# RWKV-7 inverse levels on four quarters of TensorE's array, with the transposed inverse in the opposite half of the partitions until the solve

## The chip, the cores and the metric

The kernel runs on one core of a Trainium2 chip. It is one program for five engines (TensorE, VectorE, ScalarE, GpSimd, SyncE), written by hand with semaphores between them. The metric is the device time of one launch in microseconds (us), as the median of several runs.

In the rows below, PE is TensorE's matmul, PEld its weight load, DVE is VectorE, ACT is ScalarE, POOL is GpSimd, and SP is SyncE, which issues the DMAs.

## The reference, cut to what matters

A two-layer decoder trunk on 256 tokens of width 1024, all in float32. Layer 0 projects the tokens into a Mamba-2 group and an RWKV-7 group (16 heads of 64 each), joins both outputs in one projection, and ends in a mixture of experts. Layer 1 is sliding-window attention and a second mixture of experts. The change touches the RWKV-7 group alone. Its reference is a recurrence over time, per head with state `s` (64x64):

```
def step(s, inp):
    r_t, w_t, k_t, v_t, a_t, b_t = inp
    sa = einsum("bhvk,bhk->bhv", s, a_t)
    s = s * w_t[:, :, None, :] + sa[..., None] * b_t[:, :, None, :] + v_t[..., None] * k_t[:, :, None, :]
    return s, einsum("bhvk,bhk->bhv", s, r_t)
```

## The kernel before, in words

The program goes in stages: input projections and the Mamba-2 group (to about 258 us), the RWKV-7 recurrence (to 394 us), output projection, router, experts of layer 0, attention, experts of layer 1. The experts' weights come from memory in blocks of 2 MB and are used once.

The recurrence is turned into matrix work over chunks of 128 tokens. Inside a chunk the terms `sa` solve a unit lower triangular system with a 128x128 matrix per head and chunk (`lower`, kept in `bar`). The kernel builds the inverse of the two 64x64 diagonal blocks by doubling. `X` holds the inverse so far and `XT` its transpose. Level `n` of `levels` (five levels, n = 0 to 4) takes the inverse from blocks of 2 << n to blocks of 4 << n:

1. TensorE multiplies `lower` with `X` (L912, "lx"), ScalarE copies the needed blocks to `TX` (L1443).
2. TensorE multiplies `XT` with `TX` (L932, the new blocks of `X`) and `TX` with `XT` (L936, the same blocks transposed), both into one bank of PSUM.
3. VectorE copies the new blocks into `X` and then into `XT` under a mask (L1860, two instructions).

`last_level` (L947, L956) then makes the 64x64 block that joins the two halves, and `solve` (L966 to L1035) applies the inverse.

Heads are worked on in pairs of tiles. A tile is 128 channels, so two heads; `w` = 0 or 1 is the tile in the pair, and `pair` runs over 0 to 3. Each of `X`, `XT` and `TX` of one `w` is 128 partitions by 4 blocks of 64: the block number `m` is (chunk, head), and the upper and lower 64 partitions (`top` and `low`, together `halfs`) hold the two 64-token halves of a chunk. So every product of a level is 64x64 by 64x64. Before the change all of them have their weights, their moving data and their output in the same half. They therefore use two of the four 64x64 quarters of the array: rows top to columns top, and rows low to columns low. Per level and `w` there are 8 products for lx, 8 at L932 and 8 at L936. A float32 product is two weight loads and two matmul instructions in the trace, so these are 16 of each.

The order on each engine is the order of the code. Between lx and the second products of levels 0, 1 and 2, TensorE does other work of the same pair: `bonus_sums`, `tokens`, `kar_scores`. On VectorE `prepare` for the next pair follows the copies of levels 0 to 3. On ScalarE `take_tokens`, `take_keys` and `decays` follow the copies to `TX`. On GpSimd `mask_keys`, `decayed_keys` and the copy `XE` (L625) run beside it all. Semaphores: `x_level` counts VectorE's copies of L1853 and L1860, `lx_taken` ScalarE's copies to `TX`, `xlx` the second products, `kar_raw` ScalarE's copies of the key scores, `solved` the finished tiles.

Of the kernel before, what the change touches and what calls it, by code (L numbers as in the profile page):

```python
# [5 lines left out]
P = 128  # L6
# [22 lines left out]
HD = 64  # L29
# [69 lines left out]
def trunk(nc, a, out):  # L99
    with ExitStack() as ctx:  # L100
# [110 lines left out]
        XE = [rb.take(NT * 2, HD) for _ in range(2)]  # L211
        TX = [rb.take(NT * 2, HD) for _ in range(4)][0:2]
        tok = [rb.take(4, P) for _ in range(2)]
# [263 lines left out]
        def _(pool):  # L477
# [135 lines left out]
            for pair in range(KD // 2):  # L613
                more = pair < KD // 2 - 1
                if more:
                    reset_inverse(pair + 1)
                mask_keys(pair, 0)
                if more:
                    decayed_keys(2 * pair + 2)
                mask_keys(pair, 1)  # L620
                pool.drain()
                for w in range(2):

                    pool.wait_ge(S("x_level"), pair * 22 + 18 + 2 * w + 2)
                    pool.tensor_copy(XE[w][HD:P], XT[2 * (pair % 2) + w][HD:P]).then_inc(S("xe_low"), 1)  # L625
                pool.drain()
                if more:
                    decayed_keys(2 * pair + 3)
# [3 lines left out]
        def _(pe):  # L632
# [228 lines left out]
            def turn_inverse(pair, w):  # L861
# [4 lines left out]
                for m in range(4):  # L866
                    for q in halfs:
                        i = pe.matmul(ps[q, 3 + 4 * w, m * HD:(m + 1) * HD], xt[q, m, :], ident[q, q], start=True,
                                      stop=True, skip_group_check=True)
                i.then_inc(S("x_turned"), 1)  # L870
# [29 lines left out]
            def levels(pair):  # L900

                for n in range(5):
                    for w in range(2):
# [19 lines left out]
                    for w in range(2):  # L923
# [4 lines left out]
                        elif pair:  # L928
                            pe.wait_ge(S("solved"), 2 * (pair - 1) + w + 1)
                        for m in range(4):  # L930
                            for q in halfs:
                                pe.matmul(ps[q, 4 * w + 2, m * HD:(m + 1) * HD], xt[q, m, :], TX[w][q, m, :],  # L932
                                          start=True, stop=True, skip_group_check=True)
                        for m in range(4):
                            for q in halfs:
                                i = pe.matmul(ps[q, 4 * w + 2, (4 + m) * HD:(5 + m) * HD], TX[w][q, m, :], xt[q, m, :],  # L936
                                              start=True, stop=True, skip_group_check=True)
                        i.then_inc(S("xlx"), 1)

            def last_level(pair):  # L940

                for w in range(2):
                    lower = bar[2 * (pair % 2) + w]
                    pe.wait_ge(S("x_level"), pair * 22 + 18 + 2 * w + 1)
                    for m in range(4):
                        c, hh = m // 2, m % 2
                        i = pe.matmul(ps[low, 4 * w + 1, m * HD:(m + 1) * HD], lower[top, hh, c, 0, low],  # L947
                                      X[w][top, m, :], start=True, stop=True, skip_group_check=True)
# [3 lines left out]
                for w in range(2):  # L952
                    pe.wait_ge(S("x_level"), pair * 22 + 18 + 2 * w + 2)
                    pe.wait_ge(S("lx_taken"), pair * 12 + 10 + w + 1)
                    for m in range(4):
                        i = pe.matmul(ps[top, 4 * w + 2, m * HD:(m + 1) * HD], TX[w][low, m, :],  # L956
                                      XT[2 * (pair % 2) + w][low, m, :], start=True, stop=True, skip_group_check=True)
                    i.then_inc(S("xe_out"), 1)

            def solve(pair):  # L960
# [3 lines left out]
                def corrections(w, c, bank):  # L964

                    xt = XT[2 * (pair % 2) + w]  # L966
                    for hh in range(2):
                        pe.matmul(ps[top, bank, hh * HD:(hh + 1) * HD], xt[top, 2 * c + hh, :], rhs[w][top, hh, c, :],
                                  start=True, stop=True, skip_group_check=True)
# [364 lines left out]
        def _(act):  # L1334
# [103 lines left out]
            for pair in range(KD // 2):  # L1438
# [22 lines left out]
                for w in range(2):  # L1461
                    act.wait_ge(S("lx"), pair * 12 + 10 + w + 1)
                    act.activation(TX[w][HD:P].rearrange("p m t -> p (m t)"), ps[HD:P, 4 * w + 1, 0:4 * HD],
                                   ACT.Copy).then_inc(S("lx_taken"), 1)
# [116 lines left out]
        def _(dve):  # L1581
# [258 lines left out]
            def set_pairs(pair, w):  # L1840
# [3 lines left out]
                for hh in range(2):  # L1844
                    for half in range(2):
                        q = slice(HD * half, HD * half + HD)
                        i = dve.copy_predicated(XT[n].rearrange("p (c h) t -> p h c t", h=2)[q, hh],
                                                bc(halves[q, 10:11, :].bitcast(I32), NT, HD), bar[n][q, hh, :, 0, q])
# [6 lines left out]
            def take_level(pair, n, w):  # L1855
# [3 lines left out]
                for side, dst in enumerate((X[w], XT[2 * (pair % 2) + w])):  # L1859
# [346 lines left out]
```

## Time and profile before

| | |
|---|---|
| median of 3 runs | 1524.2 us (1523.07 to 1528.0) |
| profiled execution | 1523.96 us |
| its span | 1522.2 us |
| TensorE busy | 1129.3 us (74%) |
| VectorE busy | 369.6 us (24%) |
| ScalarE busy | 204.1 us (13%) |
| GpSimd busy | 61.7 us (4%) |
| moved by DMA | 452.79 MB, mean 297 GB/s |

The span is the time from the first to the last instruction in the trace; the execution's own time is 1.8 us longer. Busy time is the union of an engine's instructions. A matmul of this trace lasts longer than the time until the next one can start, since matmuls are pipelined, so what TensorE spends on a group is read from the starts, or from the chain of waits, and not from the sum of durations.

### The profile page before, as it was taken

The page shows a single profiled execution, that of the slowest core. Times are in us where ns is not written, and L with a number is a line of the kernel's source. Part 1 is how long each engine was busy: PE and PEld are TensorE (multiplying, and loading weights), DVE is VectorE, ACT ScalarE, POOL GpSimd, SP SyncE. Part 2 cuts the span into 40 slices and gives each one's busy share as a digit, 9 for nine tenths or more (in the row PEclk, how much of TensorE's full clock was granted, in tenths as well). Part 3 has the DMA queues.
Part 4 walks back from the last instruction along what each step waited for, and adds up shares of the span by engine and source line. Part 5 has one row for each costly group of instructions (what it writes and reads, how often), then busy time and mean ns, then how long its engine had stood idle before and what let it go on. Part 6 is the DMA issues. An engine that isn't in the chain of part 4 may idle for free.

```text
span 1522.2 us, 19966 instructions
## 1 busy us (share of the span) xinstructions
PE 1129.3 (74%) x8584; PEld 654.0 (43%) x8584; DVE 369.6 (24%) x975; ACT 204.1 (13%) x473; POOL 61.7 (4%) x178
## 2 busy tenths in 40 slices
PE   7799997999999565565565678989855655656655
PEld 6687886888645121221221225765312212212211
DVE  1254678654224100100100101152201001001001
ACT  2024121333102000000000002253000000000000
POOL 6000002222000000000000000000000000000000
PEclk9899998999999787887788789999977877887878
DMA  6642321001268999999999999322899999999996
GB/s 152 193 139 84 111 84 56 3 3 58 112 270 329 429 427 428 427 428 427 428 428 428 427 415 357 143 117 111 348 428 428 427 428 427 428 429 426 428 427 261
DMA packets 88212, 452.79 MB, mean 297 GB/s; under 512 B 18317, under 2 KB 50231, under 8 KB 66615
## 3 DMA queue, kind: packets, MB, share of 16 engines
q1 hardware_dynamic: 88119, 451.44, 73.2%
q8 instruction: 72, 1.18, 0.3%
q14 instruction: 21, 0.17, 0.0%
HBM read 450.37 MB, written 1.05 MB: 297 GB/s over the span
## 4 chain that ended last, share of the span: by engine, by line
PE 48%; DMA 42%; SPq 4%; DVE 3%; issue 1%; ACT 1%; DVEq 1%; ACTq 0%
DMA arena<-in_moe_w_gate 15%; DMA arena<-in_moe_w_down 15%; DMA arena<-in_moe_w_up 11%; PE ps L1151 9%; PE ps L661 7%; PE ps L709 5%; PE ps L832 4%; PE ps L1185 4%; PE ps L1162 2%; PE ps L822 2%; SPq L320 2%; PE ps L912 1%; SPq L397 1%; PE ps L932 1%; PE ps L936 1%
## 5 line engine op out<-in xcount | busy, mean ns | idle before, releaser
L1151 PE MATMUL ps<-arena 128*32 128x512 f32 x1792 | 256.1, 735 | 241.5 <-DMA arena<-in_moe_w_gate 145.6
L1151 PEld LDWEIGHTS ps<-arena 128*32 128x32 f32 x1792 | 70.5, 132 | 426.0 <-issue 426.0
L1185 PE MATMUL ps<-arena 128*32 128x512 f32 x896 | 129.8, 744 | 87.9 <-DMA arena<-in_moe_w_down 87.9
L661 PE MATMUL ps<-arena 128*128 128x256 f32 x576 | 128.8, 386 | 11.9 <-DMA arena<-in_e_w_in 9.9
L2102 DVE TENSOR_TENSOR arena<-arena,ps 128x512 f32<-128x512 f32 x16 | 11.0, 688 | 511.2 <-PE ps L1151 502.0
L661 PEld LDWEIGHTS ps<-arena 128*128 128x128 f32 x576 | 110.8, 193 | 28.6 <-DMA arena<-in_e_w_in 10.3
L1185 PEld LDWEIGHTS ps<-arena 128*32 128x32 f32 x896 | 35.9, 133 | 172.4 <-issue 172.4
L709 PE MATMUL ps<-arena 128*128 128x256 f32 x416 | 95.1, 386 | 0.7 <-ACT arena L1390 0.7
L709 PEld LDWEIGHTS ps<-arena 128*128 128x128 f32 x416 | 79.9, 194 | 14.6 <-issue 2.7
L2107 DVE COPY arena<-ps 128x512 f32<-128x512 f32 x16 | 11.1, 692 | 246.9 <-PE ps L1185 219.2
L1074 PEld LDWEIGHTS ps<-arena 128*128 128x128 f32 x512 | 59.3, 194 | 14.0 <-issue 14.0
L1113 PE MATMUL ps<-arena 128*128 128x512 f32 x128 | 61.1, 621 | 1.8 <-DVE arena L2107 1.8
L1074 PE MATMUL ps<-arena 128*128 128x128 f32 x512 | 62.0, 280 | 0.4 <-DVE arena L2046 0.4
L832 PE MATMUL ps<-arena 128*128 128x512 f32 x128 | 56.0, 593 | 0.0
L1508 ACT ACTIVATE arena<-ps 128x512 f32<-128x512 f32 x16 | 9.6, 598 | 344.1 <-PE ps L1151 315.0
L1510 ACT ACTIVATE arena<-ps 128x512 f32<-128x512 f32 x16 | 9.6, 597 | 339.8 <-PE ps L1174 339.8
L1113 PEld LDWEIGHTS ps<-arena 128*128 128x128 f32 x128 | 23.8, 196 | 40.8 <-issue 40.8
L832 PEld LDWEIGHTS ps<-arena 128*128 128x128 f32 x128 | 24.0, 190 | 28.3 <-issue 28.2
L1516 ACT ACTIVATE arena<-ps 128x512 f32<-128x512 f32 x16 | 9.6, 597 | 182.0 <-PE ps L1185 160.9
L2063 DVE TENSOR_TENSOR arena<-ps,gains 128x512 f32<-128x512 f32 x32 | 22.1, 692 | 38.4 <-PE ps L1074 38.4
L1860 DVE COPY_PREDICATED arena<-halves,ps 128x128 f32<-128x128 int32 x80 | 21.6, 328 | 35.1 <-PE ps L936 35.1
L1162 PE MATMUL ps<-arena 128*32 128x512 f32 x256 | 27.9, 593 | 0.0
(355 smaller groups left out, 1223.6 us busy)
## 6 DMA issues: line engine op xcount, KB each, us to landing
arena<-in_moe_w_gate SPq DMA_DIRECT2D x64, 2048.0 KB, 21.7
arena<-in_moe_w_up SPq DMA_DIRECT2D x64, 2048.0 KB, 20.4
arena<-in_moe_w_down SPq DMA_DIRECT2D x64, 2048.0 KB, 20.4
arena<-in_e_w_in SPq DMA_DIRECT2D x25, 1024.0 KB, 5.5
arena<-in_e_w_out SPq DMA_DIRECT2D x4, 2048.0 KB, 8.4
arena<-in_o_w_in SPq DMA_DIRECT2D x6, 1024.0 KB, 13.4
arena<-in_o_w_out SPq DMA_DIRECT2D x2, 2048.0 KB, 10.0
h<-in_x SPq DMA_DIRECT2D x2, 512.0 KB, 4.0
```

The lines of the kernel that those rows point to most:

```text
L320: sp.dma_start(dst, src, allow_slow_non_contiguous=True).then_inc(S(loaded), 16)
L661: i = pe.matmul(ps[:, b, 0:T], w[:, s, k, half * P:(half + 1) * P], x[:, k, :], start=(k == 0), stop=(k == KD - 1))
L709: i = pe.matmul(ps[:, n % 2, 0:T], ring[:, q % RING, k, n % 2 * P:(n % 2 + 1) * P], hnT[:, k, :], start=(k == 0), stop=(k == KD - 1))
L822: i = pe.matmul(ps[:, 2 * t + cols, :], src[:, j, t * P:(t + 1) * P], w[:, j, cols * BANK:(cols + 1) * BANK], start=False, stop=(j == KD / ...
L832: i = pe.matmul(ps[:, 2 * t + cols, :], src[:, j, t * P:(t + 1) * P], w[:, j, cols * BANK:(cols + 1) * BANK], start=(first and j == 0), st ...
L1074: i = pe.matmul(ps[:, bank, k * P:(k + 1) * P], hf[:, t, (4 * part + k) * P:(4 * part + k + 1) * P], sel[:, t, :], start=(t == 0), stop=(t ...
L1113: i = pe.matmul(ps[:, 2 * t + half, :], gT[:, t, :], ys[:, half * BANK:(half + 1) * BANK], start=first, stop=last, skip_group_check=True)
L1151: strips_together(kind, block, lambda q, k, half, w, start, stop: pe.matmul(ps[32 * q:32 * q + 32, 4 + kind, :], xg[:, k, q * SLOTS:(q + 1 ...
L1162: i = pe.matmul(ps[32 * q:32 * q + 32, 4 + kind, :], xg[:, 2 * j + kk2, q * SLOTS:(q + 1) * SLOTS], w_up[place][:, q, kk2, :], start=(j == ...
L1185: strips_together(2, block, lambda q, k, half, w, start, stop: pe.matmul(ps[32 * q:32 * q + 32, 6 + half, :], hidT[:, k, q * SLOTS:(q + 1) ...
L1860: dve.copy_predicated(dst.rearrange("p m (b r t) -> p m b r t", r=2, t=2 << n)[:, :, :, side, :], bc(half_blocks(halves[:, 5 * side + n, : ...
L2063: tt(xg[:, q, :], ps[:, 6 + part, :].rearrange("p (k s) -> p k s", k=4), bc(gains[:, 2 * l + 1, q].unsqueeze(2), 4, P), ALU.mult).then_inc ...
```

## The change

Three things change together.

`XT` is kept in the opposite half of the partitions: the transposed inverse of the top 64 tokens lies in the low partitions, and the other way round. lx now reads weights and data in one half and writes the other half of PSUM, so `TX` lies in the opposite half as well. The second products of both kinds then read the opposite half; one kind writes back to its own half and the other stays in the opposite half. So the second products of one `w` use all four quarters of the array. They are issued alternately, and no longer the eight of one kind and then the eight of the other.

The two kinds go to two banks of PSUM: the new blocks of `X` to bank 4w + 2 as before, the transposed ones to bank 4w + 1 in levels 0 to 2, which lx writes too, and to bank 4w in levels 3 and 4. For this lx of levels 1, 2 and 3 waits for VectorE's second copy (`XT`) of the level before, where it waited for the first (`X`). The second products of level 3 wait for `kar_raw` as well.

The solve needs the transposed inverse in its own half. GpSimd makes that copy (`XA`), in addition to `XE`, which now crosses halves. `turn_inverse`, `set_pairs` and `last_level` follow the new places, with as many instructions as before.

```
-        TX = [rb.take(NT * 2, HD) for _ in range(4)][0:2]
+        TX = [rb.take(NT * 2, HD) for _ in range(2)]
+        XA = [rb.take(NT * 2, HD) for _ in range(2)]
...
                     pool.wait_ge(S("x_level"), pair * 22 + 18 + 2 * w + 2)
-                    pool.tensor_copy(XE[w][HD:P], XT[2 * (pair % 2) + w][HD:P]).then_inc(S("xe_low"), 1)
+                    pool.tensor_copy(XA[w][0:HD], XT[2 * (pair % 2) + w][HD:P])
+                    pool.tensor_copy(XE[w][HD:P], XT[2 * (pair % 2) + w][0:HD]).then_inc(S("xe_low"), 1)
...
-                            pe.wait_ge(S("x_level"), pair * 22 + 2 + 4 * (n - 1) + 2 * w + 1)
+                            pe.wait_ge(S("x_level"), pair * 22 + 2 + 4 * (n - 1) + 2 * w + (2 if n < 4 else 1))
                         for m in range(4):
                             c, hh = m // 2, m % 2
-                            for q in halfs:
-                                i = pe.matmul(ps[q, 4 * w + 1, m * HD:(m + 1) * HD], lower[q, hh, c, 0, q],
+                            for q, other in (halfs, halfs[::-1]):
+                                i = pe.matmul(ps[other, 4 * w + 1, m * HD:(m + 1) * HD], lower[q, hh, c, 0, q],
                                               X[w][q, m, :], start=True, stop=True, skip_group_check=True)
...
+                        if n == 3:
+                            pe.wait_ge(S("kar_raw"), 2 * pair + 1)
                         for m in range(4):
-                            for q in halfs:
-                                pe.matmul(ps[q, 4 * w + 2, m * HD:(m + 1) * HD], xt[q, m, :], TX[w][q, m, :],
+                            for q, other in (halfs, halfs[::-1]):
+                                pe.matmul(ps[q, 4 * w + 2, m * HD:(m + 1) * HD], xt[other, m, :], TX[w][other, m, :],
                                           start=True, stop=True, skip_group_check=True)
-                        for m in range(4):
-                            for q in halfs:
-                                i = pe.matmul(ps[q, 4 * w + 2, (4 + m) * HD:(5 + m) * HD], TX[w][q, m, :], xt[q, m, :],
-                                              start=True, stop=True, skip_group_check=True)
+                                i = pe.matmul(ps[other, 4 * w + (n < 3), (4 + m) * HD:(5 + m) * HD],
+                                              TX[w][other, m, :], xt[other, m, :], start=True, stop=True,
+                                              skip_group_check=True)
...
-                        i = pe.matmul(ps[low, 4 * w + 1, m * HD:(m + 1) * HD], lower[top, hh, c, 0, low],
+                        i = pe.matmul(ps[top, 4 * w + 1, m * HD:(m + 1) * HD], lower[top, hh, c, 0, low],
...
-                        ps[:, 4 * w + 2, side * 4 * HD:(side + 1) * 4 * HD].rearrange(
+                        ps[:, 4 * w + (2 if side == 0 else n < 3), side * 4 * HD:(side + 1) * 4 * HD].rearrange(
```

On TensorE, from lx to the second products of the first `w` at level 3 of the first pair. Before:

```order
L912 MATMUL ps<-arena 64x64 [waits x_level]
L912 MATMUL ps<-arena 64x64 x7
L912 MATMUL ps<-arena 64x64 [waits x_level]
L912 MATMUL ps<-arena 64x64 x7
L932 MATMUL ps<-arena 64x64 [waits x_level,lx_taken]
L932 MATMUL ps<-arena 64x64 x7
L936 MATMUL ps<-arena 64x64 x8
```

In the changed program at the same place (L914 is lx, L936 and L938 are the two kinds of second product):

```order
L914 MATMUL ps<-arena 64x64 [waits x_level]
L914 MATMUL ps<-arena 64x64 x7
L914 MATMUL ps<-arena 64x64 [waits x_level]
L914 MATMUL ps<-arena 64x64 x7
L936 MATMUL ps<-arena 64x64 [waits kar_raw,x_level,lx_taken]
L938 MATMUL ps<-arena 64x64
```

The last two rows then go on alternating, to eight of each kind, so the number of products stays the same and their order becomes one of each kind in turn. `kar_raw` is waited for at this level alone.

On GpSimd, between the mask of the second tile's key scores and the keys of the next pair. Before:

```order
L602 AFFINE_SELECT arena<-arena 128x1024 [waits kar_raw]
L625 COPY arena<-arena 64x256 [waits x_level] x2
L592 TENSOR_TENSOR arena<-arena 128x256 [waits projected,decay_exp]
L593 TENSOR_TENSOR arena<-arena 128x256
L596 TENSOR_TENSOR arena<-arena 128x256 [waits kk_ready]
```

In the changed program (L626 writes `XA`, L627 writes `XE`):

```order
L603 AFFINE_SELECT arena<-arena 128x1024 [waits kar_raw]
L626 COPY arena<-arena 64x256 [waits x_level]
L627 COPY arena<-arena 64x256
L626 COPY arena<-arena 64x256 [waits x_level]
L627 COPY arena<-arena 64x256
L593 TENSOR_TENSOR arena<-arena 128x256 [waits projected,decay_exp]
L594 TENSOR_TENSOR arena<-arena 128x256
L597 TENSOR_TENSOR arena<-arena 128x256 [waits kk_ready]
```

The two copies have become four, and the three instructions that make the keys of the next pair stand behind them.

## Rows read from the trace of the kernel before

**Rows 1.** The page: the chain that ended last, share of the span by engine.
```profile
PE 48%; DMA 42%; SPq 4%; DVE 3%; issue 1%; ACT 1%; DVEq 1%; ACTq 0%
```

**Rows 2.** Stretches: us; busy (x) of PE, PEld, DVE, ACT, POOL; clock, DMA, GB/s.
```profile
250.00:262.00 12.00, 7.45 (x64) 5.84 (x65) 9.99 (x21) 0.00 (x0) 1.31 (x4) 0.78 0.49 176
296.70:329.90 33.20, 33.01 (x702) 29.17 (x700) 20.59 (x71) 11.98 (x37) 8.53 (x12) 1.00 0.01 3
```

**Rows 3.** Chain of waits, 300 to 317 us: start us, us, what.
```profile
301.93 0.68 PE ps L912 x16
...
311.51 0.47 PE ps L932 x16
...
316.38 0.31 DVE arena L1860
...
316.73 0.68 PE ps L947 x8
```

**Rows 4.** Timeline of the second pair: start us, us, instruction [idle before <-releaser].
```profile
299.30 0.54 PEld L932 LDWEIGHTS ps<-arena 64*64 64x64 f32 x16 [0.16 <-issue]
...
300.50 0.73 DVE L1860 COPY_PREDICATED arena<-halves,ps 128x128 f32<-128x128 int32 x2 [0.77 <-PE ps L936]
...
304.19 0.54 PEld L932 LDWEIGHTS ps<-arena 64*64 64x64 f32 x16 [0.33 <-issue]
...
306.32 0.49 DVE L1860 COPY_PREDICATED arena<-halves,ps 128x128 f32<-128x128 int32 x2 [0.44 <-PE ps L936]
...
308.35 0.54 PEld L932 LDWEIGHTS ps<-arena 64*64 64x64 f32 x16 [0.33 <-issue]
...
310.21 1.16 PEld L912 LDWEIGHTS ps<-arena 64*64 64x64 f32 x32
...
310.88 1.35 DVE L1732 SCALAR_TENSOR_TENSOR arena<-arena,par 128x256 f32<-128x256 f32 x2
...
311.29 0.55 PEld L932 LDWEIGHTS ps<-arena 64*64 64x64 f32 x16
...
312.49 0.50 DVE L1860 COPY_PREDICATED arena<-halves,ps 128x128 f32<-128x128 int32 x2 [0.26 <-PE ps L936]
...
314.24 0.55 PEld L932 LDWEIGHTS ps<-arena 64*64 64x64 f32 x16
...
316.94 0.40 POOL L625 COPY arena<-arena 64x256 f32<-64x256 f32 x1 [0.54 <-DVE arena L1860]
...
317.33 0.73 PEld L857 LDWEIGHTS ps<-arena 64*128 64x128 f32 x8
...
319.36 0.73 POOL L596 TENSOR_TENSOR arena<-arena 128x256 f32<-128x256 f32 x1
...
321.40 0.73 PEld L857 LDWEIGHTS ps<-arena 64*128 64x128 f32 x8
```

**Rows 5.** Timeline of TensorE's matmuls at the end of the levels.
```profile
315.94 0.27 PE L947 MATMUL ps<-arena 64*64 64x64 f32 x1
315.99 0.28 PE L936 MATMUL ps<-arena 64*64 64x64 f32 x3
316.05 0.22 PE L947 MATMUL ps<-arena 64*64 64x64 f32 x1
316.05 0.27 PE L936 MATMUL ps<-arena 64*64 64x64 f32 x2
316.11 0.22 PE L947 MATMUL ps<-arena 64*64 64x64 f32 x1
316.11 0.22 PE L936 MATMUL ps<-arena 64*64 64x64 f32 x1
```

**Rows 6.** Chain of waits, 394 to 532 us.
```profile
416.11 27.47 PE ps L832 x64
...
477.16 13.91 PE ps L1162 x128
```

**Rows 7.** SyncE's queue, 200 to 600 us: whom it waited for: us, times, longest.
```profile
SPq L399 <- PE ps L832: 35.0, 1, 35.0
```

More of the change, by code:

```diff
@@ L866, in turn_inverse @@
                 for m in range(4):
-                    for q in halfs:
-                        i = pe.matmul(ps[q, 3 + 4 * w, m * HD:(m + 1) * HD], xt[q, m, :], ident[q, q], start=True,
-                                      stop=True, skip_group_check=True)
+                    for q, other in (halfs, halfs[::-1]):
+                        i = pe.matmul(ps[q, 3 + 4 * w, m * HD:(m + 1) * HD], xt[other, m, :], ident[other, other],
+                                      start=True, stop=True, skip_group_check=True)
                 i.then_inc(S("x_turned"), 1)
@@ L929, in levels @@
                             pe.wait_ge(S("solved"), 2 * (pair - 1) + w + 1)
+                        if n == 3:
+                            pe.wait_ge(S("kar_raw"), 2 * pair + 1)
                         for m in range(4):
-                            for q in halfs:
-                                pe.matmul(ps[q, 4 * w + 2, m * HD:(m + 1) * HD], xt[q, m, :], TX[w][q, m, :],
+                            for q, other in (halfs, halfs[::-1]):
+                                pe.matmul(ps[q, 4 * w + 2, m * HD:(m + 1) * HD], xt[other, m, :], TX[w][other, m, :],
                                           start=True, stop=True, skip_group_check=True)
-                        for m in range(4):
-                            for q in halfs:
-                                i = pe.matmul(ps[q, 4 * w + 2, (4 + m) * HD:(5 + m) * HD], TX[w][q, m, :], xt[q, m, :],
-                                              start=True, stop=True, skip_group_check=True)
+                                i = pe.matmul(ps[other, 4 * w + (n < 3), (4 + m) * HD:(5 + m) * HD],
+                                              TX[w][other, m, :], xt[other, m, :], start=True, stop=True,
+                                              skip_group_check=True)
                         i.then_inc(S("xlx"), 1)
@@ L955, in last_level @@
                     for m in range(4):
-                        i = pe.matmul(ps[top, 4 * w + 2, m * HD:(m + 1) * HD], TX[w][low, m, :],
-                                      XT[2 * (pair % 2) + w][low, m, :], start=True, stop=True, skip_group_check=True)
+                        i = pe.matmul(ps[top, 4 * w + 2, m * HD:(m + 1) * HD], TX[w][top, m, :],
+                                      XT[2 * (pair % 2) + w][top, m, :], start=True, stop=True, skip_group_check=True)
                     i.then_inc(S("xe_out"), 1)
@@ L964, in corrections @@
                 def corrections(w, c, bank):
-                    xt = XT[2 * (pair % 2) + w]
                     for hh in range(2):
-                        pe.matmul(ps[top, bank, hh * HD:(hh + 1) * HD], xt[top, 2 * c + hh, :], rhs[w][top, hh, c, :],
+                        pe.matmul(ps[top, bank, hh * HD:(hh + 1) * HD], XA[w][top, 2 * c + hh, :], rhs[w][top, hh, c, :],
                                   start=True, stop=True, skip_group_check=True)
@@ L1462, in _ @@
                     act.wait_ge(S("lx"), pair * 12 + 10 + w + 1)
-                    act.activation(TX[w][HD:P].rearrange("p m t -> p (m t)"), ps[HD:P, 4 * w + 1, 0:4 * HD],
+                    act.activation(TX[w][0:HD].rearrange("p m t -> p (m t)"), ps[0:HD, 4 * w + 1, 0:4 * HD],
                                    ACT.Copy).then_inc(S("lx_taken"), 1)
@@ L1845, in set_pairs @@
                     for half in range(2):
-                        q = slice(HD * half, HD * half + HD)
-                        i = dve.copy_predicated(XT[n].rearrange("p (c h) t -> p h c t", h=2)[q, hh],
+                        q, other = (slice(HD * x, HD * x + HD) for x in (half, 1 - half))
+                        i = dve.copy_predicated(XT[n].rearrange("p (c h) t -> p h c t", h=2)[other, hh],
                                                 bc(halves[q, 10:11, :].bitcast(I32), NT, HD), bar[n][q, hh, :, 0, q])
```

## The prediction

> **What bounds the kernel now.** I read the chain of waits first. By engine it is TensorE 48% and DMA 42% [rows 1]. The change lies in the RWKV-7 recurrence (262 to 394 us), so the question is what ends last there. In the second pair TensorE is busy 33.01 of 33.20 us at a granted clock of 1.00, while VectorE is busy 20.59 us, ScalarE 11.98, GpSimd 8.53 and DMA 1% [rows 2]. The chain goes from one TensorE group to the next: L912, then L932 with 0.47 us for the eight products of one `w` [rows 3], then as many of L936. It leaves TensorE only for single copies of VectorE [rows 3]. So TensorE is the bound in the levels, but with little to spare: each level is also a loop TensorE, ScalarE, TensorE, VectorE. What a shorter TensorE group is worth depends on that loop.
>
> **How fast two, three and four quarters go.** Sixteen matmul instructions in 0.47 us [rows 3] are one per 29.2 ns on two quarters, or one per 58 ns on each. At the end of the levels a third quarter is seen at work. The products of L947 (rows top to columns low) start at 315.94, 316.05 and 316.11 while L936 of the other `w` still runs on its two quarters, with three instructions from 315.99, two from 316.05 and one at 316.11 [rows 5]. So all three keep one start per 58 ns, and L947 even goes ahead of L936 instructions that stand before it in the program. Two of the three quarters share their rows and two share their columns. The fourth quarter only repeats such a sharing on the other side. Four column strips of full height run side by side elsewhere: 128 instructions of L1162, 512 columns each, take 13.91 us (109 ns each) where 64 of L832, also 512 columns but on the whole array, take 27.47 us (429 ns each) [rows 6]. That is four at once without loss. I take 58 ns per quarter with all four busy: 32 instructions, the second products of one `w`, in 0.47 us instead of 0.93.
>
> **The terms.** A level is measured from the start of its second products (w = 0). Four lags come from the second pair.
> - From the start of lx to the start of the second products, with ScalarE's copy between: 310.21 to 311.29, 1.08 us [rows 4].
> - From the start of the second products of w = 0 to VectorE's copy: 311.29 to 312.49, 1.20 us, of which 0.93 are the products and 0.27 the lag [rows 4]. After: 0.47 + 0.27 + 0.02 for the later starts of four interleaved quarters = 0.76.
> - VectorE's two copies take 0.50 us, or 0.73 in level 0 [rows 4]; the first alone 0.31 [rows 3]. From its end to the next TensorE start 0.04 to 0.05 [rows 3].
> - So after the start of the second products, `X` is ready at 0.76 + 0.31 + 0.04 = 1.11 and `XT` at 0.76 + 0.50 + 0.05 = 1.31. For w = 1 add 0.47.
>
> Level by level, to the next second products, before and after:
> - Level 0. lx of w = 1 began 2.63 after (299.30 to 301.93) [rows 3, 4]. After, VectorE's four copies run back to back from 0.76, less what two neighbours overlap, to 1.98, and lx of w = 1 waits for the last of them: 2.04. Gain 0.59. ScalarE's tokens and TensorE's filler follow unchanged.
> - Level 1. Before, VectorE's copies for w = 1 start at 306.32, 2.13 after 304.19 [rows 4]; with 0.30 for the first and 0.05, lx could go at 2.48. After: 0.47 + 1.31 = 1.78. Gain 0.70.
> - Level 2. Before, 308.35 to 311.29 = 2.94 [rows 4]. After, lx of w = 0 waits for `XT` (1.31, in effect 1.30) and the second products come 1.08 later: 2.38. Gain 0.56.
> - Level 3. Before, 311.29 to 314.24 = 2.95 [rows 4]. After, lx of level 4 waits for `X` alone: 1.11 + 1.08 = 2.19. Gain 0.76.
> - Level 4. Before, the last lx of w = 1 starts at 316.73, 2.49 after [rows 3, 4]. After: 0.47 + 1.11 = 1.58. Gain 0.91. L947 loses its head start beside L936, but the second `w` set the time there.
>
> The sum is 3.52 us per pair. The rest of a pair (L857 at 317.33 and on, 16 us) keeps its products, and the lx groups keep two quarters and their pace. Four pairs give 14.1 us. The cost of the new waits is in it: waiting for the second copy instead of the first takes 0.20 us at levels 1 and 2 and 0.29 at level 0, 0.69 per pair. Without them the gain would be near 4.2 us per pair; all the TensorE time taken out is 10 x 0.467 = 4.67.
>
> **What was costed at nothing, and its cover.**
> - VectorE's `prepare` after level 2 takes 1.35 us [rows 4]. With the copies before it, it would end 2.98 after the start of level 2, and the next copies are wanted at 2.38 + 0.76 = 3.14. Cover 0.16; if it is gone, that much per pair.
> - The wait for `kar_raw` at level 3: the keys are copied by ScalarE during level 2, over 2 us earlier.
> - GpSimd's two more copies of 0.40 us per pair [rows 4]. Behind them in its queue stand the next pair's keys, which ended at 319.36 + 0.73 = 320.09, and TensorE took them at 321.40 [rows 4]. Copies for both `w` put them back by some 0.7 us against a cover of 1.3. A copy that crosses halves is not in the trace. By its own row it costs 0.40; if it cost twice that, some 0.3 us would show in three pairs, 1 us in all. I take nothing.
> - `set_pairs` and lx that cross halves: same number, same shape. I take zero, with 1 us either way.
>
> **What follows the recurrence.** SyncE issues the experts' first weights when TensorE's projection is done (L399 waits 35.0 us for L832 [rows 7]), and TensorE's own work stands in the chain from 394 us to there [rows 6]. Nothing there is tied to a fixed time, so the experts' DMA, the bound of that stage, starts earlier by the full gain and ends earlier by it.
>
> Profiled execution 1523.96 - 14.1 = 1509.9 us. The median of the runs shown, 1524.2, is 0.2 above that execution: forecast 1510.
>
> **Rivals.**
> 1. *Three at a time.* The fourth quarter adds nothing to the rate of three, 58/3 = 19.5 ns per instruction [rows 5]: 0.62 us per `w`. A level set by w = 0 loses 0.16, one set by w = 1 loses 0.31: 1.26 per pair, 5 in all. 1515. For it: nothing in the trace has four short products at once. Against: the strips of rows 6. Chance 7%.
> 2. *The clock falls.* In the levels TensorE would idle some 15% of the time. At 250 to 262 us, with 7.45 of 12.00 busy, the clock was 0.78 [rows 2], between the levels of 1.2 and 2.4 GHz. If a fifth of the level time ran at 1.2 GHz, with every group twice as long (about 1.6 us per level), 6.4 us of the gain would go: 1516. Against: 85% busy lies nearer the 99% of the second row. Chance 3%.
> 3. *A floor on the start of a matmul.* If no two starts could average less than 25 ns, one `w` would take 32 x 25 = 0.80 us. Then level 0 loses 0.04, levels 1 and 2 gain 0.04 each, 3 gains 0.24 and 4 gains 0.25: 0.5 per pair, 1522. Against: nine starts lie between 315.94 and 316.11 where L936 and L947 meet, 21 ns from one to the next [rows 5]. Chance 3%. The Trainium skill (TensorE: Matmul & The Clock Gate, "Wait — 56ns, not 53.3ns?") has such a rule: start to start never falls under about 25 ns, however short the matmul. By that page the time would be 1522; the trace speaks against it for matmuls on different quarters.
> 4. *No overlap of quarters that share rows.* The second products stay at 0.93 us, and the new waits remain: 0.69 per pair, 2.8 us. 1527. It is slower. It is also the case that the change does not do what it says. Against: L936 and L947 share the top rows and overlapped. Chance 7%.
> 5. *Changing the quarter costs a load.* When L947 takes over a quarter, its first two starts are 0.106 us apart and not 0.058 [rows 5]. If each change of quarter within a half of the rows cost that, one `w` would be 8 x 0.106 + 8 x 0.058 = 1.31 us instead of 0.93, 0.76 more per level for both `w`: 3.8 + 0.69 per pair, 18 us. 1542, slower. The change turns to a loss once a pair of load and matmul takes more than about 27 ns on average: 0.80 us per `w` gains 0.5 per pair and 0.93 loses 0.69. Chance 4%.
>
> **How the numbers follow.** The forecast holds with 76%; its own range is 1506.5 to 1513, from the waits' rounding, the two unknown crossings and the spread of runs. With rivals 1 and 2 the range 1506.5 to 1518 holds 86%, less a little at the edges. A difference within 0.3% (4.6 us) is what a measurement of this kernel can't tell from none. Faster: 76 + 7 + 3 = 86%. The same: rivals 3 and 4, 10%. Slower: rival 5, 4%.
>
> **What the changed profile would show.** The second products of one `w` start over 0.47 us, with L938 and L936 side by side. VectorE's first copy comes 0.76 after them, not 1.20. The second pair takes 29.7 us, not 33.2. Second products are 4.3, 3.45, 2.4 and 2.2 us apart. TensorE shows idle time before lx that VectorE ends (some 0.3 us at levels 1 to 3), and the output projection starts near 380 us. The forecast is wrong if the products take over 0.8 us, if GpSimd's keys or VectorE's `prepare` end the new gaps, or if the clock falls between 262 and 380 us.

## The result, and the profile after

The changed kernel takes 1505.2 us (median of 4 runs, 1504.1 to 1509.6). The kernel before took 1523.6 us beside it (4 runs, 1521.4 to 1528.0). The ratio is 0.9886, with a 95% interval from 0.9866 to 0.9906. The forecast was 1510.0 with a range of 1506.5 to 1518: faster was right, the range missed the time by 1.3 us on the low side. Of the 4.8 us between forecast and time, 0.6 lie in the kernel before, which took 1523.6 here and not the 1524.2 that the forecast started from. The profiled execution took 1504.25 us, its span is 1502.5.

The chain by engine, from the page of the changed kernel, which answers to [rows 1]:

```profile
PE 46%; DMA 43%; SPq 4%; DVE 4%; issue 1%; DVEq 1%; ACT 1%; ACTq 0%
```

TensorE's share of the chain fell from 48% to 46%, and VectorE's rose from 3% to 4%. Two stretches of the changed kernel, with the columns of [rows 2]; the second is the second pair again:

```profile
250.00:262.00 12.00, 7.00 (x80) 5.75 (x80) 10.53 (x25) 0.52 (x2) 1.31 (x4) 0.78 0.48 176
292.20:321.30 29.10, 28.15 (x686) 24.03 (x684) 21.09 (x70) 11.52 (x36) 9.28 (x14) 1.00 0.01 3
```

The pair is about 4 us shorter in this cut than in [rows 2]; from one pair's first lx to the next's it is 29.72 and was 33.20. The granted clock stays at 1.00. So the idle time in the levels did not bring it down here.

VectorE in the same pair (timeline: start us, us, instruction), and the mask of GpSimd beside it:

```profile
302.56 0.96 DVE L1862 COPY_PREDICATED arena<-halves,ps 128x128 f32<-128x128 int32 x4 [1.39 <-PE ps L938]
...
304.93 0.96 DVE L1862 COPY_PREDICATED arena<-halves,ps 128x128 f32<-128x128 int32 x4
305.80 1.21 DVE L1737 SCALAR_TENSOR_TENSOR arena<-arena 128x256 f32<-128x256 f32 x1
306.93 0.41 DVE L1739 TENSOR_TENSOR arena<-arena 128x256 f32<-128x256 f32 x1
307.43 0.89 DVE L1862 COPY_PREDICATED arena<-halves,ps 128x128 f32<-128x128 int32 x4
```

```profile
305.63 1.10 POOL L603 TENSOR_SCALAR_AFFINE_SELECT arena<-arena 128x1024 f32<-128x1024 f32 x1 [0.20 <-ACT arena L1435]
```

The four copies of a level now start 2.37 apart (302.56, 304.93) and then 2.50 (307.43). The last distance was forecast at 2.19. `prepare` at level 3 (L1737) takes 1.21 us here, beside GpSimd's mask, and the chain of waits passes through it:

```profile
304.93 0.76 DVE arena L1862 x3
...
305.89 1.11 DVE arena L1737
307.01 0.34 DVE arena L1739
...
307.43 0.31 DVE arena L1862
...
307.79 1.14 PE ps L950 x16
```

In the kernel before, the same instruction (L1735) took 0.43 us. It began in the last 0.16 us of the mask:

```profile
312.88 1.10 POOL L602 TENSOR_SCALAR_AFFINE_SELECT arena<-arena 128x1024 f32<-128x1024 f32 x1 [0.94 <-ACT arena L1433]
313.82 0.43 DVE L1735 SCALAR_TENSOR_TENSOR arena<-arena 128x256 f32<-128x256 f32 x1
```

TensorE's matmuls in the middle of one group of second products (level 0, w = 0):

```profile
294.13 0.22 PE L936 MATMUL ps<-arena 64*64 64x64 f32 x1
294.14 0.22 PE L938 MATMUL ps<-arena 64*64 64x64 f32 x1
294.14 0.22 PE L936 MATMUL ps<-arena 64*64 64x64 f32 x1
294.15 0.22 PE L938 MATMUL ps<-arena 64*64 64x64 f32 x1
294.19 0.22 PE L936 MATMUL ps<-arena 64*64 64x64 f32 x1
294.20 0.22 PE L938 MATMUL ps<-arena 64*64 64x64 f32 x1
```

Four starts lie within 20 ns, and the next four follow 58 ns later. That is the rate that was forecast: 14.6 ns per instruction. The second products of one `w` take 0.46 to 0.47 us, where both kinds took 0.93.

Where the time went between the two traces, by the starts of the same instructions:

| stretch | before | after |
|---|---|---|
| start to L857 (before), L859 (after) | 246.2 | 245.2 |
| to the first lx | 15.2 | 14.5 |
| first lx to the end of the recurrence | 132.6 | 119.2 |
| output projection, router's logits | 69.0 | 69.0 |
| router, from its logits to L1162 (after: L1164) | 14.1 | 11.5 |
| the rest, 1045 us | 1045.1 | 1043.1 |

The recurrence gives 13.4 us where 14.1 were forecast. The span fell by 19.7. So most of the error is not in the recurrence: 6.3 us were gained elsewhere. Only the set-up ahead of the first lx has instructions that the change touches; the other stages are as they were.

### The profile page after: what moved, and what is told of

It is laid out like the page before. It is cut to its first block, busy times and chain, and to the rows that moved or that the text cites. A ratio compares the mean times of both kernels' runs of the same rounds, so it can differ in the third digit from the quotient of the medians.

```text
span 1502.5 us, 19974 instructions
## 1 busy us (share of the span) xinstructions
PE 1109.5 (74%) x8584; PEld 633.9 (42%) x8584; DVE 372.7 (25%) x975; ACT 204.1 (14%) x473; POOL 65.4 (4%) x186
## 4 chain that ended last, share of the span: by engine, by line
PE 46%; DMA 43%; SPq 4%; DVE 4%; issue 1%; DVEq 1%; ACT 1%; ACTq 0%
DMA arena<-in_moe_w_gate 16%; DMA arena<-in_moe_w_down 15%; DMA arena<-in_moe_w_up 11%; PE ps L1153 9%; PE ps L663 7%; PE ps L711 5%; PE ps L1187 4%; PE ps L834 4%; PE ps L1164 2%; PE ps L824 2%; SPq L321 2%; SPq L398 1%; PE ps L914 1%; DMA arena<-in_e_w_in 1%; SPq L402 1%
## 5 line engine op out<-in xcount | busy, mean ns | idle before, releaser
L1076 PEld LDWEIGHTS ps<-arena 128*128 128x128 f32 x512 | 58.4, 192 | 14.1 <-issue 14.1
L1115 PE MATMUL ps<-arena 128*128 128x512 f32 x128 | 59.1, 605 | 1.8 <-DVE arena L2109 1.8
L834 PE MATMUL ps<-arena 128*128 128x512 f32 x128 | 56.0, 593 | 0.0
L1164 PE MATMUL ps<-arena 128*32 128x512 f32 x256 | 27.9, 593 | 0.0
L824 PE MATMUL ps<-arena 128*128 128x512 f32 x64 | 27.8, 592 | 0.0
## 6 DMA issues: line engine op xcount, KB each, us to landing
arena<-in_o_w_in SPq DMA_DIRECT2D x6, 1024.0 KB, 13.7
```

The lines of the kernel that those rows point to most:

```text
L824: i = pe.matmul(ps[:, 2 * t + cols, :], src[:, j, t * P:(t + 1) * P], w[:, j, cols * BANK:(cols + 1) * BANK], start=False, stop=(j == KD / ...
L834: i = pe.matmul(ps[:, 2 * t + cols, :], src[:, j, t * P:(t + 1) * P], w[:, j, cols * BANK:(cols + 1) * BANK], start=(first and j == 0), st ...
L1076: i = pe.matmul(ps[:, bank, k * P:(k + 1) * P], hf[:, t, (4 * part + k) * P:(4 * part + k + 1) * P], sel[:, t, :], start=(t == 0), stop=(t ...
L1115: i = pe.matmul(ps[:, 2 * t + half, :], gT[:, t, :], ys[:, half * BANK:(half + 1) * BANK], start=first, stop=last, skip_group_check=True)
L1164: i = pe.matmul(ps[32 * q:32 * q + 32, 4 + kind, :], xg[:, 2 * j + kk2, q * SLOTS:(q + 1) * SLOTS], w_up[place][:, q, kk2, :], start=(j == ...
```

## The experiments

### The two kernels once more

`after_again` and `before_again` are the changed kernel and the one before, unedited.

> The changed kernel once more, unchanged. Its first runs were 18.4 us under those of the kernel before, while the recurrence in the trace (first lx to the first head-mean product) was only 13.4 us shorter. Theory A (the recurrence gives some 14 us; the rest is where TensorE's clock falls in stages that the change does not touch, the router above all, and a late first DMA): in this trace the recurrence is again 119.2 us within 0.5; from the first router sum to the first expert product it is 11.5 or 14.1 us depending on the clock there, and over several runs the gain lies between 14 and 19 us. Theory B (the gain of 18 to 20 us is the change's own, by a route that I have not seen): the stages behind the recurrence are again 4 us shorter than before, in this trace too, at the same places.

> The kernel before once more, unchanged, for the scatter of the stages outside the recurrence. Theory A: the stretch from the first router sum to the first expert product is sometimes 11.5 us and sometimes 14.1 us in this kernel as well, with the granted clock at half in the long ones; ratio to itself 1.000 within 0.2%. Theory B: it is 14.1 us again, as always before the change.

The changed kernel: 1506.3 us (1503.2 to 1512.4, 6 runs), ratio 0.9909 (0.9891 to 0.9928). The kernel before: 1522.0 (1519.4 to 1524.2, 11 runs), ratio 1.0000 (0.9990 to 1.0009), and 1521.7 over the 23 runs beside both. The recurrence took 119.4 and 132.5 us, the router 11.5 and 14.1, as in the first traces. The 1.7 us in the first two rows of the table did not come back: before and after, these stretches took 245.2 and 245.1 us, and 14.5 us in both, so they belonged to the one execution of the kernel before. The difference in the last row did: 1044.8 and 1041.9 us. The medians are 15.4 apart here, against 18.4 in the first comparison. The changed kernel's single runs spread over 9 us, more than the 6.5 us of the forecast's own range. Its median of 1506.3 lies below the range too, by 0.2 us.

Theory A had expected 11.5 us at times in the router of the kernel before as well, but both its traces have 14.1. Theory B had expected the stages behind the recurrence to be shorter again, and they were, by 2.6 and 2.9 us. So this gain comes back with the same program. Whether the change owns it is what the kernels with one edit in both test, further down.

The router's two traces differ in one place. The chain of the kernel before:

```profile
467.43 0.69 PE ps L1096 x2
468.12 0.37 PE ps L1098 x2
468.50 0.85 PE ps L1101 x4
469.35 3.57 PE ps L1067 x4
472.92 4.23 PE ps L1074 x32
```

and that of the changed kernel at the same work:

```profile
452.40 0.43 PE ps L1098 x2
452.84 0.21 PE ps L1100 x2
...
455.68 3.81 PE ps L1076 x32
```

The granted clock is 0.76 over the first stretch and 0.85 over the second:

```profile
463.00:477.10 14.10, 11.59 (x52) 8.10 (x52) 6.83 (x39) 5.17 (x9) 0.00 (x0) 0.76 0.70 279
```

```profile
447.90:459.40 11.50, 10.09 (x50) 6.20 (x49) 6.83 (x39) 5.25 (x9) 0.00 (x0) 0.85 0.86 344
```

In the kernel before, the lower level (1.2 GHz) lies on the small products and on two idle products (L1067, four instructions, 3.57 us). TensorE is thus late for the gather. In the changed kernel the lower level ends earlier, while VectorE picks the experts, and no idle product stands in the chain. The code is the same; only when the clock falls is not.

### The second products in two blocks

```
                             for q, other in (halfs, halfs[::-1]):
                                 pe.matmul(ps[q, 4 * w + 2, m * HD:(m + 1) * HD], xt[other, m, :], ...)
+                        for m in range(4):
+                            for q, other in (halfs, halfs[::-1]):
                                 i = pe.matmul(ps[other, 4 * w + (n < 3), (4 + m) * HD:(5 + m) * HD], ...)
```

> The changed kernel, but with the second products of one w in blocks: the eight that make X, then the eight that make its transpose (banks, quarters and waits as in the changed kernel). Theory A (each quarter of the array takes its next instruction as soon as it is within some 30 instructions of the front, so the program's order within a w does not matter): the second products of one w still start over 0.5 us and the time stays within 3 us of the changed kernel. Theory B (only quarters that alternate in the program run side by side; the look-ahead is a few instructions): 0.93 us per w as before the change, all of the level's gain is lost and the added waits stay: about 1524 to 1527 us.

1511.8 us (1507.0 to 1515.0, 6 runs), ratio 0.9932 (0.9913 to 0.9951); recurrence 124.8 us. The second products of one `w` take 0.59 us: neither the 0.47 of the alternating order nor 0.93. Matmuls at one `w` of level 2 in this kernel (L936 the first kind, L940 the second):

```profile
305.47 0.51 PE L936 MATMUL ps<-arena 64*64 64x64 f32 x10
305.77 0.27 PE L940 MATMUL ps<-arena 64*64 64x64 f32 x2
305.81 0.28 PE L936 MATMUL ps<-arena 64*64 64x64 f32 x3
305.87 0.22 PE L940 MATMUL ps<-arena 64*64 64x64 f32 x1
```

The second kind starts beside the first when ten of the first kind's sixteen have started, then both run. So TensorE itself takes instructions of a free quarter ahead of those that wait for a busy one, but here not over all sixteen. The recurrence is 5.4 us longer than in the repeated run of the changed kernel. Of that, 4.8 are the 0.12 us of each of the forty groups; the rest is not traced down. Theory A had the overlap right and its cost, at most 3 us, too low; theory B fails.

### The wait for `XT`, in the kernel before

```
-                            pe.wait_ge(S("x_level"), pair * 22 + 2 + 4 * (n - 1) + 2 * w + 1)
+                            pe.wait_ge(S("x_level"), pair * 22 + 2 + 4 * (n - 1) + 2 * w + (2 if n < 4 else 1))
```

> The kernel before with one edit: lx of levels 1 to 3 waits for VectorE's second copy (XT) instead of the first, as the changed kernel does. My sum put this wait at 0.29 + 0.20 + 0.20 us per pair, 2.8 us in all: 1526.4. A rival: the wait is hidden behind TensorE's own backlog, 0 to 0.5 us in all.

1525.9 us (12 runs, 1518.3 to 1530.8), ratio 1.0025 (1.0006 to 1.0044). In the second pair the levels are 5.17, 4.35 and 3.14 us apart, where they were 4.89, 4.16 and 2.94: 0.28 + 0.19 + 0.20 = 0.67 per pair. The forecast's 0.69 for the new waits holds. The median alone would not show it, as the runs spread over 12 us. The fourth pair of the trace took 34.6 us instead of 30.9, with the granted clock at 0.50 over 386.6 to 393.2 us, so this recurrence took 138.1 us.

### The mask of GpSimd left out

This kernel leaves out most of GpSimd's work on the second tile of each pair: one element of the key scores is masked, and the others stay unmasked.

```
+                if w:
+                    v = v[:, 0:1, 0:1, 0:1]
+                    pool.affine_select(v, v, [[0, 1], [1, 1], [1, 1]], ALU.is_gt, 0.0, base=0,
+                                       channel_multiplier=-1).then_inc(S("kar_ready"), 1)
+                    return
```

> The changed kernel without GpSimd's mask of the second tile's key scores (one element of it is masked, so the semaphore still counts; the key products of that tile are left unmasked). In the changed kernel VectorE's first instruction of prepare after level 3 (L1737) takes 1.2 us, and the mask (1.10 us) starts 0.17 us before it. Theory A (VectorE's instruction waits for GpSimd's mask to end): L1737 there takes 0.43 us, VectorE's copies of level 4 start 0.3 us earlier, and from the second products of level 4 to the next pair's scores it is 2.2 us and not 2.5, in pairs 0 to 2: about 1 us in all, near 1505. Theory B (something of its own makes it long): still 1.2 and 2.5 us.

VectorE and GpSimd in this kernel, at the place of the rows above (L1742 is `prepare`'s instruction, L605 what is left of the mask):

```profile
306.12 0.42 DVE L1742 SCALAR_TENSOR_TENSOR arena<-arena 128x256 f32<-128x256 f32 x1
306.45 0.42 DVE L1744 TENSOR_TENSOR arena<-arena 128x256 f32<-128x256 f32 x1
```

```profile
305.95 0.18 POOL L605 TENSOR_SCALAR_AFFINE_SELECT arena<-arena 128x1 f32<-128x1 f32 x1 [0.22 <-ACT arena L1440]
```

The instruction takes 0.42 us instead of 1.21. From the second products of level 4 to the next pair's scores it is 2.33 and 2.19 us in the second and third pair instead of 2.52. That settles the cause of the missed level: VectorE stands behind GpSimd's mask. In the first pair it is 2.62, with a gap of the kind that the next experiment looks at. The recurrence took 118.3 us, about 1.0 less than with the mask, as theory A had it, but only half of that is the mask's: 0.2 and 0.3 us in the second and third pair. The fourth pair, which has no `prepare`, is 0.5 shorter, because its gap is missing. The whole kernel did not gain: 1508.9 us (4 runs, ratio 0.9920, 0.9896 to 0.9944), and its router took 14.2 us with the granted clock at the lower level for 6.8 us.

With the mask VectorE's instruction ends at 307.01, 0.28 after the mask ends at 306.73; alone it lasts 0.42. So it has waited for most of the mask. The Trainium skill (SBUF — State Buffer, "SBUF: two separate sides") has this as a lock: of a VectorE instruction with two inputs in SBUF and a GpSimd instruction that reads SBUF, the one that starts first holds their shared ports to its end, and the other is blocked meanwhile. The trace agrees, with 0.79 us lost against a mask of 1.10 that had started 0.17 us earlier. In the kernel before, the instruction ended 0.27 us after the mask, which cost it nothing.

### Thirty-two products ahead of the recurrence

```
+            for _ in range(32):
+                pe.matmul(ps[top, 2, 0:HD], ident[top, top], ident[top, top], start=True, stop=True,
+                          skip_group_check=True)
             for w in range(2):
                 turn_inverse(0, w)
```

> The changed kernel with 32 more products of 64x64 by 64 (128 instructions) on TensorE ahead of the recurrence, in a stretch where it waits for VectorE; their output is overwritten. In the last pair of the changed kernel TensorE stops for 0.75 us (0.86 in the second trace) in the middle of the second products of level 4, w = 1, with no semaphore to wait for, and for 0.26 us at the same place of the first pair. Theory A (its instructions had not been fetched; they come in pieces of 256): with the pieces' bounds moved by half a piece the stops move to other instructions or vanish. Theory B (a stop that belongs to that place of the program): they stay at w = 1 of level 4 in pairs 3 and 0.

This looks into gaps that no semaphore explains. In the changed kernel TensorE's last group of level 4 in the fourth pair has one. The chain there:

```profile
366.84 0.48 issue
367.32 0.27 PE ps L936
```

and in the repeated run, at the same instruction:

```profile
366.75 0.59 issue
```

With 32 more products ahead, the gap of the fourth pair is gone, and one stands in the same group of the third pair:

```profile
334.94 0.24 issue
```

So the gap does not belong to the work, as theory B had it. The position in TensorE's program alone doesn't set it either: the kernel without the mask has TensorE's program unchanged, and its fourth pair took 27.63 us instead of 28.14, with no gap in its chain. The instructions themselves come by DMA in pieces; of the changed kernel the page has:

```profile
q8 instruction: 72, 1.18, 0.3%
```

That is 16 KB a piece. A late piece would explain the gaps; which piece carries which instruction the trace does not tell, so this cause is not shown. The time is 1510.8 us (one run). The recurrence took 117.2 us, 2.0 less than in the changed kernel. Of that, 1.7 lie in the first pair: in the changed kernel the granted clock is 0.50 over 259.8 to 263.8 us, and here it is 1.00 over 250 to 289. The router then took 14.5 us, and its logits ahead of it 0.8 more than usual, with 13.7 us at the lower level.

### Four idle products behind the router's logits

```
-                idle_products(2, 3)
+                idle_products(4, 3)
```

> The changed kernel with four instead of two idle products of TensorE after the router sums of each layer, so that it works while VectorE picks the experts. From the first router rank product to the first expert product: 11.5 us in the changed kernel's two traces, 14.1 in the kernel before's, where the granted clock is at half for 6.8 us. Theory A (that difference is the clock alone): 11.5 us here, and this kernel equals the changed one, 1504 to 1507. Rival: the added products are late and push the rank products back, up to 1.7 us per layer: 1508 to 1510.

> The kernel before with the same four idle products. Theory A: the stretch from the first rank product to the first expert product falls from 14.1 to 11.5 us, the kernel gains 2.6 us (about 1519), and against the other warm kernel the change is worth 13.4 to 14.5 us, its value in the recurrence alone. Theory B (what the changed kernel gains behind the recurrence is its own): 14.1 us stays, and the two warm kernels differ by 16 to 18 us.

In the kernel before the edit gains: 1517.8 us (7 runs), ratio 0.9964 (0.9950 to 0.9978), router 12.1. In the changed kernel the median is higher: 1508.4 us (6 runs from 1503.6 to 1513.0), ratio 0.9898 (0.9874 to 0.9922), router 13.3. The idle products now stand in both chains, and the products behind them wait for their end, as the rival of the expectation had it:

```profile
460.82 5.21 PE ps L1067 x8
```

```profile
455.20 6.35 PE ps L1069 x8
```

The trace of the changed kernel also has a fall of the clock, to 0.50 over 372.1 to 382.1 us. It lies in `solve` of the fourth pair, behind the levels, and that pair took 32.6 us instead of 28.1. That pair there, and in the changed kernel without the edit:

```profile
349.00:381.50 32.50, 31.49 (x691) 27.52 (x688) 9.52 (x33) 9.33 (x26) 3.79 (x6) 0.85 0.09 34
```

```profile
350.40:378.50 28.10, 26.80 (x660) 22.95 (x658) 8.20 (x29) 9.66 (x27) 3.79 (x6) 1.00 0.01 3
```

The medians differ by 9.5 us. That is no clean measure of the change. The six runs of the changed kernel fall into two groups, three from 1503.6 to 1505.2 and three from 1511.6 to 1513.0, the traced one (1512.1) among the latter. The kernel before has six runs from 1516.5 to 1518.3 and the traced one at 1523.6, with a granted clock of 0.55 over 989 to 1008 us. Between the lower group of each the change is worth some 13 us.

### Both edits, in both kernels

> The changed kernel with 32 short products ahead of turn_inverse and four idle products instead of two behind the router's logits, the two edits that were tried apart. Theory A (outside the recurrence the changed kernel differs from the one before only by where the half clock falls, so a kernel with both edits keeps what each gave): first lx to the end of the head mean 117 to 117.5 us where it was 119.4, because the granted clock is at half for about 3.4 us of the first pair and not 6.8; router stretch 11.5 to 14.3; median about 1504. Theory B (the 32 products only move the clock fall elsewhere, as with after_shift, which had 13.7 us at half in the router): recurrence 117, router 18, median 1509 or more.

> The same two edits in the kernel before the change. Theory A (the change is worth what the recurrence shows, 13.4 us, and the rest is the phase of the clock, the same in both now): recurrence 130 to 130.5 us, 13 above that of the changed kernel with the same edits; median 13 above it, about 1517. Theory B (part of the change's gain is a favourable clock of its own): the recurrence differs by 13 but the medians by 17 or more, as in the plain pair. A difference of medians under 11 would say that scatter between programs is as large as the effects outside the recurrence.

The changed kernel: 1510.3 us (1508.4 to 1511.7, 5 runs), ratio 0.9924 (0.9906 to 0.9942). The kernel before: 1523.9 us (1521.9 to 1528.9, 11 runs), ratio 1.0012 (0.9999 to 1.0024). The recurrence took 117.6 and 130.7 us and the router 13.1 and 13.2. So the recurrences differ by 13.1 us and the medians by 13.6. The rest of the two programs behaves alike here: it is 17.4 us from the first logits to the experts' first product in both, and 1049.0 and 1049.8 behind it. Then what the change is worth is what the recurrence shows. That is what theory A expected of the difference. The level of both medians it had 6 to 7 us lower. The chain shows where a part of that went, here in the changed kernel with both edits:

```profile
908.54 2.80 issue
911.34 1.13 PE ps L1072 x2
912.47 0.89 PE ps L642 x8
913.36 4.05 issue
917.41 1.88 PE ps L642 x8
```

The second pause, 4.05 us in the transposes ahead of attention, is in the three kernels with the 32 products (2.47, 4.05, 4.26 us) and in no other trace. The first pause is in all twelve traces (0.81 to 3.03 us). The clock then also fell: 0.77 over 912.3 to 920, where the changed kernel has 1.00 at the same work. So in these traces 32 added products went with 2 us gained in the recurrence and with a pause of 2.5 to 4.3 us some 650 us later, which neither theory had. What starts the pause is not shown.

No version that was run beats the changed kernel.

## Why the prediction was right or wrong

**Rate of four quarters: right.** One start per 58 ns on each, 0.47 us for 32 instructions. Rivals 1, 3, 4 and 5 fall with it. The 0.106 us that rival 5 feared at each change of quarter appears once, at the start of a group (293.97 to 294.07), and not again within it. The Trainium skill's floor of 25 ns from start to start (TensorE: Matmul & The Clock Gate, "Wait — 56ns, not 53.3ns?") does not bind matmuls on different quarters: 14.6 ns were measured.

**The levels: right in four of five.** Measured from one level's second products to the next: 4.38, 3.45, 2.36, 2.18 us; forecast 4.30, 3.45, 2.38, 2.19. The lag of VectorE's first copy held (0.76 from the start of the products: 293.97 to 294.73).

**Level 4: the term was mis-sized, a second step that failed.** From its second products to the next pair's scores it was 3.10 us before. With the gain of 0.91 it would be 2.19; measured are 2.52. The prediction looked for the cover of `prepare` behind level 2. It held there, with 0.10 us left of the 0.16 expected (in the changed kernel `prepare` starts at 303.43 and lasts 1.40, and the next copies start at 304.93). It did not look at `prepare` behind level 3. GpSimd's mask starts 1.59 us after the second products of level 3 before the change and 1.46 after it, so it keeps its place in the level; both times the wait before it ends with ScalarE's copy of the key scores. VectorE's copies are done 0.9 us earlier, so `prepare` starts 1.63 us after these products and not 2.53, right behind the start of the mask. The experiment without the mask shows the cost: of the 0.33 us over the forecast it gave back 0.19 and 0.33 in the second and third pair.

**GpSimd's two more copies: costed at nothing, and they cost nothing here.** The four copies took 0.40 to 0.68 us each, across halves as well, and in the second pair the next pair's keys ended at 312.59, ahead of TensorE's scores at 312.92.

**The rest of a pair: "keeps its products", costed at nothing; it gained 0.35 us.** `turn_inverse` now uses quarters off the diagonal. Before, one of its two groups stood alone in the chain and the group of the solve ahead of it too; after, they alternate:

```profile
326.40 0.58 PE ps L982 x8
326.98 0.46 PE ps L868 x16
```

```profile
318.26 0.07 PE ps L870 x3
318.33 0.05 PE ps L984
318.38 0.07 PE ps L870 x3
318.44 0.05 PE ps L984
```

This reading rests on the two chains; no run separates it. The two errors nearly cancel: the second pair took 29.72 us, forecast 29.7, and that agreement is luck.

**Four pairs: 13.4 us, not 14.1.** The gains by pair are 3.65, 3.47, 3.48 and 2.75. The fourth has the gap in level 4, 0.48 us of its chain, that went elsewhere when the program was shifted. The forecast had no term for such gaps.

**"Nothing there is tied to a fixed time, so it ends earlier by the full gain": this is the step that failed.** The prediction put the effect on the stages behind the recurrence at zero. Their length depends on where TensorE's clock falls and where its program pauses, and both move from program to program. In the first two traces this gave 2.6 us in the router and 2.0 behind it, in the repeated ones 2.6 and 2.9. Another 1.7 us lay ahead of the recurrence and did not come back. That the router's part is the clock's is seen in its rows (0.76 and 0.85 granted) and in the kernel without the mask, whose router took 14.2 us with the same code. What moves the clock's falls and the pauses stays open.

With both edits in both kernels the medians differ by 13.6 us, with the idle products alone by 9.5 (between two groups of runs), unedited by 18.4 and 15.4. The forecast of 14.1 was thus close to what the change is worth in its own stretch, 13.1 to 13.4, and not to the difference of one pair of programs. A term of zero should have carried a range of several microseconds to both sides; the range reached 3.5 below the forecast and 8 above.

**Rival 2 (the clock falls in the levels).** No trace shows it there: in the levels of the second to the fourth pair the granted clock is 1.00 in the changed kernel, and only the first pair has a fall, as before the change. Falls were seen in `solve` of the fourth pair, where they cost 4.5 us in one edited version and about 3 in the kernel before with the added wait. These are of the order of the 6.4 that the rival named, but at another place, behind the levels. The clock's falls come and go from program to program, so they belonged in the range and not in a rival of 3%.

## What to carry to other kernels

Small products that use only the diagonal quarters of the array leave half of it idle: put the operands of every other product in the opposite half of the partitions and issue the two kinds alternately, and both run at full pace, as they did here. When a loop becomes faster, look at each helper behind each of its steps, not only at the tightest, and at what the other engine on the same ports does in that moment. Read the worth of an edit from its own stretch in the trace: the rest of a program can move the total by several microseconds either way, and then a range must say so.

## What the runs showed of the hardware

- Four 64x64 quarters run independently, also where they share rows or columns: 14.6 ns per load and matmul in float32, 58 ns on each quarter.
- TensorE starts instructions of a free quarter ahead of earlier ones that wait. With the two kinds in blocks of sixteen instructions the second began after ten of the first, and a group took 0.59 us instead of 0.47.
- A VectorE instruction with two inputs took 0.42 us alone and 1.21 when it started 0.17 us behind GpSimd's mask of 1.10.
- TensorE pauses for 0.2 to 4.3 us with no wait that the trace shows. The pauses in the recurrence moved when instructions were added ahead of them, and one was missing with TensorE's program unchanged.
